# Layer norm sums kept in PSUM, weight units kept between passes, and a second gram in the RWKV triangle

**Trace summary.** How to read it: one execution, slowest core, us unless ns; L and a number is a source line. 1 busy time by engine, 2 the same in 40 slices (tenths; PEclk the granted TensorE clock), 3 DMA queues, 4 the chain that set the end, 5 groups by cost and what they waited for, 6 DMA issues and landing times.

```text
span 3947.1 us, 74231 instructions
## 1 busy us (share of the span) xinstructions
PE 3538.1 (90%) x31266; PEld 3376.4 (86%) x31266; DVE 1968.2 (50%) x2390; ACT 1072.1 (27%) x1487; POOL 1230.5 (31%) x570
## 2 busy tenths in 40 slices
PE   8998887789999999889997876778689999999979
PEld 7997787779999999889996445777589999999969
DVE  1663554586454444665412225445467444544574
ACT  2365332242111111141013334222324111111141
POOL 3333532554333333333332000000074333333323
PEclk9999999889999999999998997999899999999989
DMA  3111001211111111112221016121221111111111
GB/s 125 57 52 52 1 0 52 71 63 49 43 43 44 46 43 43 49 50 84 90 76 47 1 46 209 36 42 35 100 75 60 43 43 43 43 43 43 43 44 70
DMA packets 107557, 216.67 MB, mean 55 GB/s; under 512 B 58688, under 2 KB 59968, under 8 KB 106752
## 3 DMA queue, kind: packets, MB, share of 16 engines
q1 hardware_dynamic: 95984, 172.84, 14.2%
q10 hardware_dynamic: 11408, 41.34, 2.7%
HBM read 176.93 MB, written 37.23 MB: 54 GB/s over the span
## 4 chain that ended last, share of the span: by engine, by line
PE 81%; DVE 8%; issue 5%; ACT 4%; DMA 1%; POOL 0%; ACTq 0%; DVEq 0%; SPq 0%; PEldq 0%; POOLq 0%
PE PS L720 55%; PE PS L737 7%; PE PS L1301 6%; PE PS L967 4%; DVE SQUARES L2135 1%; PE PS L1266 1%; PE PS L1367 1%; PE PS L751 1%; PE PS L1323 1%; DVE Y L2151 1%; DVE YSUM L2176 1%; PE PS L1244 1%; PE PS L1241 1%; DVE XL L2155 1%; PE PS L1226 0%
## 5 line engine op out<-in xcount | busy, mean ns | idle before, releaser
L720 PE MATMUL PS<-XH,WHI 128*128 128x274 f32 x4320 | 1253.4, 290 | 11.4 <-ACT RN L1519 6.2
L720 PE MATMUL PS<-XL,WHI 128*128 128x274 f32 x4320 | 1252.9, 290 | 0.0
L720 PE MATMUL PS<-XH,WLO 128*128 128x274 f32 x4320 | 1251.0, 290 | 0.0
L838 POOL TENSOR_TENSOR WHI<-RAW,EPS 128x1024 fp32r<-128x1024 f32 x242 | 473.8, 1958 | 2454.5 <-PE PS L720 1418.4
L720 PEld LDWEIGHTS PS<-XH,WHI 128*128 128x128 f32 x4320 | 816.4, 189 | 14.3 <-issue 9.0
L720 PEld LDWEIGHTS PS<-XL,WHI 128*128 128x128 f32 x4320 | 817.9, 189 | 0.0
L720 PEld LDWEIGHTS PS<-XH,WLO 128*128 128x128 f32 x4320 | 817.4, 189 | 0.0
L841 POOL TENSOR_TENSOR WLO<-RAW,WHI 128x1024 fp32r<-128x1024 f32 x242 | 634.7, 2623 | 19.0
L720 PE MATMUL PS<-HH,WHI 128*128 128x274 f32 x1280 | 372.1, 291 | 0.4 <-DVE Y L2239 0.3
L720 PE MATMUL PS<-HH,WLO 128*128 128x274 f32 x1280 | 370.3, 289 | 0.0
L720 PE MATMUL PS<-HL,WHI 128*128 128x274 f32 x1280 | 369.5, 289 | 0.0
(11 more groups left out here) (430 smaller groups left out, 5613.4 us busy)
## 6 DMA issues: line engine op xcount, KB each, us to landing
RAW<-in_units SPq DMA_DIRECT2D x242, 512.0 KB, 3.5
prepared_rows<-PREP SPq DMA_DIRECT2D x8, 1096.0 KB, 5.5
CIN<-prepared_rows SPq DMA_DIRECT2D x17, 512.0 KB, 5.2
c_rows<-DX ACTq DMA_DIRECT2D x14, 548.0 KB, 2.8
RKV<-c_rows SPq DMA_DIRECT2D x4, 1644.0 KB, 9.9
X<-in_x SPq DMA_DIRECT2D x8, 548.0 KB, 9.1
XR<-in_x ACTq DMA_DIRECT2D x8, 548.0 KB, 11.9
bonus_gate_rows<-BG SPq DMA_DIRECT2D x4, 1096.0 KB, 5.1
```

The costliest lines, as they stand in the source:

```text
L720: last = nc.tensor.matmul(PS[:, 4 * slot + b, 0:width], wt[:, ring, w], r[:, k, b * width:(b + 1) * width], start=n == 0, stop=n == 3 * nk ...
L838: nc.gpsimd.tensor_tensor(WHI[:, s, :], RAW[:, s, :], ZERO.to_broadcast([128, 1024]), ALU.add)\
```

**Old kernel.**

| what | value |
|---|---|
| profiled execution, its own time | 3948.91 us |
| its span in the trace | 3947.1 us |
| mean granted TensorE clock, share of full | 0.954 |
| TensorE matmul busy | 3538.1 us, 90% |
| VectorE busy | 1968.2 us, 50% |
| ScalarE busy | 1072.1 us, 27% |
| GpSimd busy | 1230.5 us, 31% |
| chain that ended last: TensorE, VectorE, issue, ScalarE | 81%, 8%, 5%, 4% |

**Task.**

```python
for i in range(DEPTH):                       # DEPTH = 2
    ...                                      # mixers; layer 1 holds the RWKV recurrence below
    mix = jnp.concatenate([a_out, b_out], axis=-1) @ w_out0        # w_out1 in layer 1
    x = layer_norm(ALPHA * x + mix, ln_mix_g[i], ln_mix_b[i])
    f_out, f_buf = conv_ffn(x, f_conv[i], ffn_w_up[i], ffn_conv_w[i], ffn_conv_b[i], ffn_w_down[i])
    x = layer_norm(ALPHA * x + f_out, ln_ffn_g[i], ln_ffn_b[i])
    x = x + jax.nn.sigmoid(x @ ple_w_gate[i] + ple_b_gate[i]) * (pe[i] @ ple_w_proj[i])

def layer_norm(x, g, b):
    mu = jnp.mean(xf, -1, keepdims=True)
    var = jnp.mean(jnp.square(xf - mu), -1, keepdims=True)
    return (xf - mu) * lax.rsqrt(var + NORM_EPS) * g + b

def step(s, xs):                             # RWKV, per token
    sa = jnp.einsum('bhvk,bhk->bhv', s, a_t)
    s = s * w_t[:, :, None, :] + sa[..., None] * b_t[:, :, None, :] + v_t[..., None] * k_t[:, :, None, :]
    return s, jnp.einsum('bhvk,bhk->bhv', s, r_t)
```

**Change tried.** Row sums and square sums of the norms gather in PSUM instead of SBUF (only the last sum is written to SBUF, for TensorE), and ScalarE writes the root to PSUM, where the scaling reads it. The two weight units that end the first pass over a column half stay in their slots and begin the second pass, in the output projection and in the first up-projections, so four fewer units are loaded per layer. The order of the norm's operations around these passes changes, and after the FFN the second half's square sums come after the first half's normalisation. There GpSimd makes four of the eight remainders. A small activation ahead of the logarithm is added. In the RWKV chunk the transposed first triangle comes from a second gram with swapped operands, not from a product with the identity; its masking is one more VectorE operation, and the stage `prep3` goes. The core of the diff:

```diff
         def squares(n, h):
 
 
-            x = SQUARES[0 if n % 2 == 1 and h == 0 else 1]
-            return row_half(x[:, 1, :] if n % 2 == 1 and h == 0 else x[:, 0, :], h), \
-                [row_half(x[:, 0, :] if n % 2 == 1 and h == 0 else x[:, 1, :], j) for j in range(2)]
+            if n % 2 == 1 and h == 0:
+                return row_half(SQUARES[0][:, 1, :], h), [row_half(SQUARES[0][:, 0, :], j) for j in range(2)]
+            total = row_half(SQUARES[1][:, 0, :], h)
+            if n % 2 == 0:
+                return total, [row_half(SQUARES[1][:, 1, :], j) for j in range(2)]
+            return total, [row_half(XH32[:, k, :], h) for k in range(8)]
+
+        SECOND_OUT, SECOND_UP = (6, 7, 0, 1, 2, 3, 4, 5), (2, 3, 0, 1)
+        POOL_LOWS = 4
...
-        FIRST = ["prep0", "prep1", "prep2", "prep3", "w1", "t1", "w2", "t2"]
-        SECOND = ["w3", "t3", "w4", "t4", "w5", "t5", "carry1", "carry2", "carry3"]
+        FIRST = ["prep0", "prep1", "prep2", "w1", "t1", "w2", "t2", "w3"]
+        SECOND = ["t3", "w4", "t4", "w5", "t5", "carry1", "carry2", "carry3"]
...
+            def low(n):
+                for k in range(POOL_LOWS):
+                    pool.wait_ge(ln_hi, 16 * n + k + 1)
+                    nc.gpsimd.tensor_tensor(row_half(XL[:, k, :], 0), row_half(Y[:, k, :], 0), row_half(XH[:, k, :], 0),
+                                            ALU.subtract).then_inc(ln_low, 1)
+
+            gate = [(OUT_UNIT[l] + 84) // 2 for l in range(2)]
+            split_units(OUT_UNIT[0] // 2 + 1, gate[0])
+            split(gate[0], 0)
+            low(1)
+            split(gate[0], 1)
+            split_units(gate[0] + 1, gate[1])
+            split(gate[1], 0)
+            low(3)
+            split(gate[1], 1)
+            split_units(gate[1] + 1, NU // 2)
...
-                with pe.Fori(0, 4) as i:
+                with pe.Fori(0, 3) as i:
                     for s in range(2):
                         pe.wait_ge(unit_split, first + 2 * i + s + 1)
                         pe.wait_ge(out_read, 2 * i + s + 1 + 18 * l)
                         matmul_half(s, s, 0, 8, XH, XL, 0).then_inc(unit_done, 1)
-                for m in range(8):
-                    pe.wait_ge(unit_split, first + 8 + m + 1)
-                    pe.wait_ge(out_read, 8 + m + 1 + 18 * l)
-                    middle = {0: lambda: mean(2 * l, 0), 3: lambda: variance(2 * l, 0)}.get(m)
-                    matmul_half(m % 2, m % 2, 0, 8, XH, XL, 1, middle).then_inc(unit_done, 1)
+                for m in (6, 7):
+                    pe.wait_ge(unit_split, first + m + 1)
+                    pe.wait_ge(out_read, m + 1 + 18 * l)
+                    matmul_half(m % 2, m % 2, 0, 8, XH, XL, 0).then_inc(half_done, 1)
+                for q, m in enumerate(SECOND_OUT):
+                    pe.wait_ge(unit_split, first + 6 + q + 1)
+                    pe.wait_ge(out_read, 8 + q + 1 + 18 * l)
+                    if q == 3:
+                        variance(2 * l, 0)
+                    matmul_half(m % 2, m % 2, 0, 8, XH, XL, 1, (lambda: mean(2 * l, 0)) if q == 0 else None).then_inc(unit_done, 1)
 
                 pe.wait_ge(gaps_zeroed, 1 + 2 * l)
                 for t in range(4):
-                    pe.wait_ge(unit_split, first + 16 + t + 1)
+                    pe.wait_ge(unit_split, first + 14 + t + 1)
                     if t < 2:
                         pe.wait_ge(out_read, 16 + t + 1 + 18 * l)
                     else:
                         pe.wait_ge(up_read, t + 49 * l)
-                    middle = {0: lambda: mean(2 * l, 1), 2: lambda: variance(2 * l, 1)}.get(t)
-                    matmul_half(t % 2, t % 2, 0, 8, XH, XL, 0, middle).then_inc(unit_done, 1)
-                for t in range(4):
-                    pe.wait_ge(unit_split, first + 20 + t + 1)
-                    if t == 0:
-                        matmul_half_rows(2, 0, 8, XH, XL, 1, lambda k: pe.wait_ge(ln_lo, 8 + k + 1 + 32 * l))\
+                    if t == 3:
+                        variance(2 * l, 1)
+                    matmul_half(t % 2, t % 2, 0, 8, XH, XL, 0, (lambda: mean(2 * l, 1)) if t == 0 else None)\
+                        .then_inc(unit_done if t < 2 else half_done, 1)
+                for q, t in enumerate(SECOND_UP):
+                    if q == 0:
+                        matmul_half_rows(2, 0, 8, XH, XL, 1, lambda k: pe.wait_ge(ln_lo, 8 + k + 1 + (32 - POOL_LOWS) * l))\
                             .then_inc(unit_done, 1)
                     else:
-                        if t >= 2:
-                            pe.wait_ge(up_read, 4 + t + 49 * l)
+                        if q >= 2:
+                            pe.wait_ge(unit_split, first + 16 + q + 1)
+                            pe.wait_ge(up_read, 4 + q + 49 * l)
...
-                    if q == 1:
+                    if q == 8:
+                        variance(2 * l + 1, 0)
                         mean(2 * l + 1, 1)
-                    if q == 6:
-                        variance(2 * l + 1, 0)
-                    if q == 15:
-                        variance(2 * l + 1, 1)
...
                 for m in range(2):
-                    pe.wait_ge(unit_split, m + first + 89)
+                    pe.wait_ge(unit_split, m + first + 85)
                     matmul_half(2 * m, m, 0, 8, XH, XL, 0)
-                matmul_half_rows(1, 0, 8, XH, XL, 1, lambda k: pe.wait_ge(ln_lo, 16 + 8 + k + 1 + 32 * l)).then_inc(unit_done, 1)
+                    if m == 0:
+                        variance(2 * l + 1, 1)
+                matmul_half_rows(1, 0, 8, XH, XL, 1,
+                                 lambda k: pe.wait_ge(ln_lo, 16 + 8 - POOL_LOWS + k + 1 + (32 - POOL_LOWS) * l)).then_inc(unit_done, 1)
                 matmul_half(3, 1, 0, 8, XH, XL, 1).then_inc(unit_done, 1)
 
...
                     tiled()
                     c_heads(stacked(b), ARI[p][:, :, 0:64], B_S[p]).then_inc(s, 1)
+                    c_heads(stacked(b, 1), B_S[p], ARI[p][:, :, 0:64]).then_inc(s, 1)
                     pe.wait_ge(c_dve[p], C_DVE.at(j, "rs"))
...
-                elif name == "prep3":
-                    pe.wait_ge(c_act[p], C_ACT.at(j, "kt"))
-                    pe.wait_ge(c_dve[p], C_DVE.at(j, "rk"))
-                    tiled()
-                    c_heads(stacked(b + 1), LM_S[p], PAIR_ID).then_inc(s, 1)
                 elif name[0] == "w":
-                    pe.wait_ge(c_dve[p], C_DVE.at(j, "tt%d" % (level - 1) if level > 1 else "lm1"))
+                    pe.wait_ge(c_dve[p], C_DVE.at(j, "tt%d" % (level - 1) if level > 1 else "rk"))
+                    if level == 1:
+                        pe.wait_ge(c_act[p], C_ACT.at(j, "kt"))
                     tiled()
                     c_heads(stacked(b + 1), LM_S[p], TT_S[p]).then_inc(s, 1)
...
             def square(n, h, k):
                 act.wait_ge(ln_sub, 16 * n + 8 * h + k + 1)
-                total, through = squares(n, h)
-                if k >= 3:
-                    act.wait_ge(ln_squares, 14 * n + 7 * h + k - 2)
-                nc.scalar.activation(through[(k - 1) % 2] if k else total, row_half(Y[:, k, :], h), ACT.Square)\
-                  .then_inc(ln_sq, 1)
+                _, through = squares(n, h)
+                if k >= len(through):
+                    act.wait_ge(ln_squares, 14 * n + 7 * h + max(1, k - 2))
+                nc.scalar.activation(through[k % len(through)], row_half(Y[:, k, :], h), ACT.Square).then_inc(ln_sq, 1)
 
             def log(n, h):
+
+                nc.scalar.activation(EPS[:, 5:6], EPS[:, 0:1], ACT.Ln, bias=1.0)
                 act.wait_ge(ln_var, 2 * n + h + 1)
                 step(nc.scalar.activation(rows(row_half(RS, h)), duo(2 + h), ACT.Ln, bias=EPS[:, 0:1], scale=1 / 1024))
 
             def root(n, h):
-                x = row_half(RS, h)
-                nc.scalar.activation(x, x, ACT.Exp, scale=-0.5).then_inc(ln_root, 1)
+                nc.scalar.activation(duo(2 + h), rows(row_half(RS, h)), ACT.Exp, scale=-0.5).then_inc(ln_root, 1)
 
...
                 n = 2 * l + 1
-                for k in range(6):
+                for k in range(8):
                     square(n, 0, k)
                     projected(k)
-                square(n, 0, 6)
-                square(n, 0, 7)
-                projected(6)
+                projected(8)
                 log(n, 0)
-                projected(7)
+                projected(9)
                 root(n, 0)
+                projected(10)
+                projected(11)
+                for k in range(8):
+                    high(n, 0, k)
+                    if k % 2:
+                        projected(12 + k // 2)
                 for k in range(8):
                     square(n, 1, k)
-                    projected(8 + k)
-                for k in range(8):
-                    high(n, 0, k)
                 log(n, 1)
                 root(n, 1)
...
             def add_square(n, h, k):
+
                 total, through = squares(n, h)
```

(146 more changed lines are left out.)

25 lines of the change are left out of this document (12 added, 13 removed).

**Outcome.** The edit saved 0.73% of the run time.

The kernel takes 3920.74 us (median; 3917.46 to 3921.35) against 3947.56 us before, measured together: the ratio is 0.9927, with a 95% interval of 0.9915 to 0.9938. It became faster, by about 27 us where 61 us were forecast, and the time lies above the range of 3858 to 3912 us.

What follows compares the result with a forecast made beforehand. TensorE was taken to bound the kernel across the layer ends, with the norms handing it work late. Savings of 38 (projection stretches) + 4 (after the FFN) + 19 (RWKV) = 61 us gave 3946 - 61 = 3885 us, range 3858 to 3912 us.

Steps and rivals of the forecast that it cites:

- The main cause of the gain: Output-projection and norm stretches: sums and root in PSUM bring square sums and scaling to 720 ns, saving 19 us per stretch.
- a gain that the forecast named without a price: Across the layer ends: filling TensorE's gaps should also give clock back, from a mean of 0.93; no size given.
- the RWKV term: RWKV chunks: removing the turning product and one of nine rounds saves 19 of 23.4 us waited for KT_S and LM_S.
- The stretch after the FFN: After the FFN: first half freed earlier, last rows arrive almost when they did; 2 us saved per layer, 4 us for two.
- The strongest way to be slower: PSUM bank clashes and serial second half after FFN add 15 us per layer, other gains vanish: about 3975 us; slower 0.02.

**Why the prediction was right about the norms and wrong about the size.**

**The main cause of the gain: right.** The forecast was that sums and root held in PSUM would bring VectorE's square sums and scaling from 1575 and 1416 ns to about 720 ns a half row, and that each output-projection stretch would lose 19 us. The traces show 732 and 776 ns, and the two stretches lost 17.7 and 18.0 us. That the sizes agree so well is partly luck. The terms of the forecast add up to 23.1 us of VectorE time in a stretch, not the 22 us that it took; VectorE's busy time there fell by 32.5 us (124.29 to 91.82); and 5.5 of the first stretch's 17.7 us came from TensorE itself, whose mean granted clock rose from 0.93 to 0.97, a gain that the forecast named without a price. With the sums and the root alone put back in SBUF, all the rest of the change kept, the kernel took 3954.8 us, 34 us more than the 3920.7 us of the change and 7 us more than before. So the 27 us that were gained rest on this one part.

What the traces show is that an operation was long only when both its tensor inputs lay in SBUF and GpSimd was already at work as it started. In the first projection stretch before the change, counting the norm's half-row operations that the timeline lists singly, the 24 of this kind took 1.68 to 2.95 us; the other 21 with both inputs in SBUF took 0.71 to 0.78 us. After the change, 40 with an input in PSUM started while GpSimd worked, and they took 0.69 to 0.78 us. The Trainium skill, in "SBUF — State Buffer", section "Who interferes with whom", states that a VectorE instruction with two SBUF inputs contends with a GpSimd instruction that reads SBUF, and that one with at most one such input, outside the two-port modes, does not. By that rule the remainders, with both inputs in SBUF, should have stayed long, and the trace agrees: 1164 ns after the change, 1151 ns before.

**The step that failed: the RWKV term.** The forecast took 19 us of the 23.4 us that TensorE waited around the product with the identity, which turned the first triangle (14.4 us for KT_S, a copy of key products, and 9.0 us for LM_S, the masked triangle), since this product and one of nine rounds go. With the old RWKV part put back alone the kernel took 3919.2 us, against 3920.7 us with the new one: the term was worth nothing. The 14.4 us were not tied to the product that went. They guard a PSUM bank from which KT_S must first be copied, and the next product writes that bank too, so the wait moved on and grew to 20.8 us. And with one round less, two exponentials stood right ahead of the copy of W_S (a doubling level's first product) in ScalarE's order; they waited for VectorE's scan, and TensorE's wait for W_S rose from 7.9 to 19.2 us. Together these two waits grew by 17.7 us, against the 9.0 us that went with LM_S. With the exponentials put behind the copy the kernel took 3913.4 us; with the key products read first as well, so that KT_S is copied earlier, it took 3895.2 us and the RWKV stretch 402.3 us, 22.6 us less than with the old RWKV part in the same program. So the order of the instructions that were left took the gain back. Whether the round alone is worth the 19 us is not shown, as reading the key products first was not tried with the old part.

**The stretch after the FFN: the reason was right, the 2 us a layer were not there.** The forecast was that the first half would be free earlier and that the second half, whose squares and root now come after it, would give most of it back. TensorE could start the gate product (x @ ple_w_gate) 75.8 us into the stretch instead of 80.8 us, and then took 31.4 us to the end of its two half passes instead of 25.9 us: +0.6 and -0.2 us in the two layers. The chain after the change shows where the 5 us went (start, duration, what):

```profile
1693.10 8.60 PE PS L744 x48
1701.70 0.94 PE PS L1076 x4
1702.66 0.72 ACT RS L1645
...
1704.69 0.64 ACT PS L1648
...
1716.62 0.74 DVE XL L2193
1717.40 1.02 PE PS L758 x6
1718.43 6.09 PE PS L744 x48
```

The second half's variance (the four matmuls of L1076) stands behind the first gate product, its root ends at 1705.3, and ScalarE's rounding paces the rows until 1717.4.

**The strongest way to be slower** (ScalarE and VectorE meeting in the same PSUM banks) did not show: the operations that moved to PSUM got shorter, and no new wait in the norms ends on one of them. By terms, the forecast of -61 us missed by 34 us. The RWKV term has 24.8 us of that by the stretches (from -19 to +5.8), the stretches after the FFN 4.4 us, the projection stretches 2.3 us, and the rest of the program 2.0 us. What belongs to the new RWKV code is the gain that did not come. The 5.8 us by which its stretch grew can't be put down to it, as the old code in the same program also took 7 us longer than before, and the cause of that was not settled.

**What to carry to other kernels.**

When a step is taken away, look at what the wait in front of it protects: if it is a buffer or a PSUM bank that the next step also writes, the wait stays and only changes its owner. When a schedule loses a round, write down the order on every engine again, as an instruction that waits on another engine holds up what stands behind it in its own queue: TensorE waited 19.2 us for W_S with the exponentials ahead of its copy, and 12.5 us with them behind it. And for an operation that is long only while GpSimd works, count its inputs in SBUF: moving one of them to PSUM about halved its mean time here and gave 13.6 of a stretch's 17.7 us, where the rest of the change gave 4.1 us.

**What the hardware showed that was not expected.**

The same RWKV loop, 7408 matmuls with the same waits for KT_S and W_S, took 417.9 us in the kernel before and 424.9 us in a program whose other parts had changed. In both, runs of 16 like matmuls stop part-way with no wait that the profile shows. In the latter it is after five of them, six times for 1.3 to 1.5 us; in the kernel before it is after four of another product, six times for 0.6 to 1.7 us (timeline of the run with the old RWKV part, then one line of the kernel before):

```profile
2511.01 0.34 PE L1332 MATMUL PS<-TT_S,LM_S 64*64 64x64 f32 x5
2512.61 0.56 PE L1332 MATMUL PS<-TT_S,LM_S 64*64 64x64 f32 x11 [1.27 <-issue]
```

```profile
2517.64 0.91 PE L1301 MATMUL PS<-W_S,TA_S 64*64 64x64 f32 x12 [1.66 <-issue]
```

The idle time put down to issue in this stretch is 36.9 us there and 31.4 us before. Another stop stands in front of the first product of the loop's body, six times in each of the two kernels, 3.0 to 3.5 us long. The Trainium skill, in "Runtime: NRT & Kernel Launch", section "Instruction fetch mechanics", states that a taken branch whose target has not been fetched makes the engine wait for its instructions; the stop at the start of the loop's body, 3.0 to 3.5 us, agrees with that, and no run here shows whether it is the cause. Differences of 5 to 7 us in this stretch should therefore not by themselves be read as the worth of a change in it.
